# Rope scores of two key blocks in the two row halves of TensorE's array

### Which function is being tuned?

```python
def apply_rope(t, cos, sin):
    t1, t2 = jnp.split(t, 2, axis=-1)
    return jnp.concatenate([t1 * cos - t2 * sin, t1 * sin + t2 * cos], axis=-1)

q_rope = apply_rope(q_rope, cos[:, :, None, :], sin[:, :, None, :])
k_rope = apply_rope(k_rope_raw, cos, sin)
s = (jnp.einsum('bqhd,bkhd->bhqk', qn, k_nope)
     + jnp.einsum('bqhr,bkr->bhqk', qr, k_rope)).astype(jnp.float32) * scale
mask = pq[:, None, :, None] >= positions[:, None, None, :]
p = jax.nn.softmax(jnp.where(mask, s, neg), axis=-1)
return jnp.einsum('bhqk,bkhd->bqhd', p.astype(v.dtype), v)
```

### Which lines change?

The queries are rotated in full before the scores: VectorE writes the cosine and the sine products of two heads into two tiles, GpSimd adds them into the queries, and VectorE copies each head's 64 rows into the other half of the partitions. The rotated key is written once and copied into the other half. The scores are computed in units of two steps (the last step of a head alone): the no-rope passes of both over 128 rows, then the rope pass of the first in rows 0 to 63 and of the second in rows 64 to 127. The weighted values of a unit follow the scores of the next unit. The early chunks of the next group follow the scores of the last unit. One work tile shares its place with the squares.

```diff
-NB = 16
-Q_LEFT = {8: 5, 9: 9, 10: 13, 11: 14, 12: 15, 13: 16}
+NB = 20
+Q_LEFT = {8: 5, 9: 11, 10: 17, 11: 18, 12: 19, 13: 20}
...
+                for pair in range(2):
+                    gp.wait_ge(v_second, NB * n + Q_LEFT[9 + pair])
+                    gp.tensor_tensor(out=qr[:, pair, :], in0=qcos[:], in1=qsin[:], op=ALU.add).then_inc(g_rope, 1)
...
-                for s in range(4 * nst + 3):
-                    if s < 4 * nst:
...
-                        for kb, q0, at, width in steps_of(n)[i]:
-                            pe.matmul(banks[bank][:, at:at + width], lhsT=Kn[:, h, kb * 128:(kb + 1) * 128],
-                                      rhs=qn[:, h, q0:q0 + width], start=True, stop=False)
-                            m = pe.matmul(banks[bank][:, at:at + width], lhsT=kdup[:, kb * 128:(kb + 1) * 128],
-                                          rhs=qr[:, h, q0:q0 + width], start=False, stop=True)
-                        m.then_inc(p_score, 1)
-                    if s >= 3:
-                        weighted_values(n, (s - 3) // nst, (s - 3) % nst)
-
-                    if n + 1 < NG and s >= 4 * nst - 2:
-                        early_chunk(n + 1, s - 4 * nst + 2)
+                def rope_rows(h, lo):
+                    return qr[lo:lo + 64, h // 2 + (0 if 64 * (h % 2) == lo else 2), :]
+
+                def nope_scores(s):
+                    h, i = s // nst, s % nst
+                    if s == 0:
+                        pe.wait_ge(a_chunk, NA * n + act_no(17) + 1)
+                        pe.wait_ge(v_second, NB * n + Q_LEFT[11])
+                        pe.wait_ge(v_dup, 4 * n + 1)
+                    elif s == 3:
+                        pe.wait_ge(v_second, NB * n + Q_LEFT[13])
+                    elif s >= 4:
+                        pe.wait_ge(a_exp, STEP0[n] + s - 3)
+                    if i == 0 and h:
+                        pe.wait_ge(v_dup, 4 * n + h + 1)
+                    for kb, q0, at, width in steps_of(n)[i]:
+                        pe.matmul(banks[s % 4][:, at:at + width], lhsT=Kn[:, h, kb * 128:(kb + 1) * 128],
+                                  rhs=qn[:, h, q0:q0 + width], start=(at > 0 or width == TG), stop=False, skip_group_check=True)
+
+                def rope_scores(s, lo):
+                    h, i = s // nst, s % nst
+                    for kb, q0, at, width in steps_of(n)[i]:
+                        m = pe.matmul(banks[s % 4][:, at:at + width], lhsT=kdup[lo:lo + 64, kb * 128:(kb + 1) * 128],
+                                      rhs=rope_rows(h, lo)[:, q0:q0 + width], start=False, stop=True, skip_group_check=True)
+                    m.then_inc(p_score, 1)
+
+                units = [u for h in range(4) for u in [(h * nst + i, h * nst + i + 1) for i in range(0, nst - 1, 2)]
+                         + [(h * nst + nst - 1,)]]
+                for u, unit in enumerate(units):
+                    for s in unit:
+                        nope_scores(s)
+                    for side, s in enumerate(unit):
+                        rope_scores(s, 64 * side)
+                    if u:
+                        for s in units[u - 1]:
+                            weighted_values(n, s // nst, s % nst)
+                if n + 1 < NG:
+                    early_chunk(n + 1, 0)
+                    early_chunk(n + 1, 1)
+                weighted_values(n, 3, nst - 1)
+                if n + 1 < NG:
+                    for i in range(2, 5):
+                        early_chunk(n + 1, i)
...
+                ve.tensor_tensor(out=kdup[0:64, t0:t0 + TG], in0=scrX[0:64, :], in1=tabu[0:64, :], op=ALU.add).then_inc(v_kr, 1)
+                ve.wait_ge(v_kr, NKR * n + 3)
+                ve.tensor_copy(out=kdup[64:128, t0:t0 + TG], in_=kdup[0:64, t0:t0 + TG]).then_inc(v_kr, 1)
...
                 for a in range(2):
-                    rows = bank[64 * a:64 * a + 64, :]
-                    ve.tensor_tensor(out=qr[0:64, 2 * pair + a, :], in0=rows, in1=tabT[0:64, :], op=ALU.mult).then_inc(v_second, 1)
-                    ve.tensor_tensor(out=qr[64:128, 2 * pair + a, :], in0=rows, in1=tabT[64:128, :],
+                    lo = 64 * a
+                    if a == 0 and (n or pair):
+                        ve.wait_ge(g_rope, 2 * n + pair)
+                    ve.tensor_tensor(out=qcos[lo:lo + 64, :], in0=bank[lo:lo + 64, :], in1=tabT[0:64, :], op=ALU.mult).then_inc(v_second, 1)
+                    ve.tensor_tensor(out=qsin[lo:lo + 32, :], in0=bank[lo + 32:lo + 64, :], in1=tabT[64:96, :],
                                      op=ALU.mult).then_inc(v_second, 1)
+                    ve.tensor_tensor(out=qsin[lo + 32:lo + 64, :], in0=bank[lo:lo + 32, :], in1=tabT[96:128, :],
+                                     op=ALU.mult).then_inc(v_second, 1)
+
+            def double_queries(n, pair):
+                for a in range(2):
+                    lo = 64 * a
+                    ve.wait_ge(g_rope, 2 * n + pair + 1)
+                    ve.tensor_copy(out=qr[64 - lo:128 - lo, 2 + pair, :], in_=qr[lo:lo + 64, pair, :]).then_inc(v_dup, 1)
...
                 rope_queries(n, 0)
                 n_win = window(n, 2, 1, n_win)
+                double_queries(n, 0)
                 rope_queries(n, 1)
                 query(n, 1)
                 if tg == 0:
                     n_win = window(n, 0, 2, n_win)
                 query(n, 2)
+                double_queries(n, 1)
                 query(n, 3)
...
-        cols[p, 1] = 0.25 if p < 64 else 0.0
+        cols[p, 1] = 0.25 if p < 64 else 0.5 if p < 96 else 0.0
```

More of the change, by code:

```diff
@@ L36 @@
 NS = 14
-NB = 16
-Q_LEFT = {8: 5, 9: 9, 10: 13, 11: 14, 12: 15, 13: 16}
+NB = 20
+Q_LEFT = {8: 5, 9: 11, 10: 17, 11: 18, 12: 19, 13: 20}
+NKR = 4
 CHUNK, SECOND = 0, 1
@@ L142, in build_nc @@
         tabu = sb("tabu", [128, TG], F32)
+        qsin = sb("qsin", [128, TG], F32)
         qn_flat = sb("qn", [128, 4 * TG], BF16)
@@ L163, in build_nc @@
         mv = sb("mv", [128, 4, 2], F32)
-        spare = sb("spare", [128, 1024], BF16)
+        qcos = tabu
+        spare = sq_bf[:].rearrange("p c t -> p (c t)")[:, 1024:2048]
         ident = mats_bf[:, 0, :]
@@ L215, in build_nc @@
         v_second = sem("v_second")
+        v_dup = sem("v_dup")
         v_rs = sem("v_rs")
@@ L225, in build_nc @@
         g_mask = sem("g_mask")
+        g_rope = sem("g_rope")
         x_t = x.rearrange("s (g t p) d -> (s g) t p d", t=4, p=128)
@@ L254, in sync_program @@
                 if n + 1 < NG:
-                    sp.wait_ge(v_kr, 6 * n + 4)
+                    sp.wait_ge(v_kr, NKR * n + 3)
                     sp.dma_start(out=posi, in_=pos_g[n + 1:n + 2, :].broadcast_to([128, TG])).then_inc(d_pos, 16)
@@ L378, in bank_left @@
                     if kind == CHUNK and i == KR_AT:
-                        pe.wait_ge(v_kr, 6 * n + 1)
+                        pe.wait_ge(v_kr, NKR * n + 1)
                     elif kind == CHUNK:
@@ L531, in moments @@
                     act.wait_ge(a_ln, 16 * n + 4 * tt + 1)
-                    act.activation(out=spare[:], in_=xres[:, tt, :], func=AF.Square, bias=mv[:, tt, 0:1], scale=1.0,
+                    act.activation(out=spare, in_=xres[:, tt, :], func=AF.Square, bias=mv[:, tt, 0:1], scale=1.0,
                                    accum_out=mv[:, tt, 1:2]).then_inc(a_ln, 1)
@@ L584, in scalar_program @@
                                    scale=SCALE).then_inc(a_exp, 1)
-                    if n + 1 < NG and s >= 4 * nst - 2:
-                        early_chunk(n + 1, s - 4 * nst + 2)
                 if n + 1 < NG:
-                    for i in range(2, EARLY):
+                    for i in range(EARLY):
                         early_chunk(n + 1, i)
@@ L639, in roped_key @@
                 ve.tensor_tensor(out=scrX[:], in0=banks[bank_of(CHUNK, KR_AT)][:], in1=tabT[:], op=ALU.mult).then_inc(v_kr, 1)
-                ve.wait_ge(v_kr, 6 * n + 1)
+                ve.wait_ge(v_kr, NKR * n + 1)
                 ve.tensor_copy(out=tabu[0:64, :], in_=scrX[64:128, :]).then_inc(v_kr, 1)
[L642 to L651, removed]
+                ve.wait_ge(v_kr, NKR * n + 2)
+                ve.tensor_tensor(out=kdup[0:64, t0:t0 + TG], in0=scrX[0:64, :], in1=tabu[0:64, :], op=ALU.add).then_inc(v_kr, 1)
+                ve.wait_ge(v_kr, NKR * n + 3)
+                ve.tensor_copy(out=kdup[64:128, t0:t0 + TG], in_=kdup[0:64, t0:t0 + TG]).then_inc(v_kr, 1)
             def window(n, g, k, n_win):
```

### What did one profiled run look like?

The page is one execution under the profiler, slowest core; times in us unless marked ns, Lnnn a source line. Parts: engine busy times, 40 slices in busy tenths (PEclk is TensorE's granted clock), DMA queues, the critical chain, the costliest instruction groups (busy, mean ns, idle before and its releaser), DMA issues.

```text
span 1345.0 us, 25620 instructions; the slowest of 8 cores (1341.1 to 1345.0 us)
## 1 busy us (share of the span) xinstructions
PE 1278.8 (95%) x7817; PEld 671.3 (50%) x7968; DVE 776.1 (58%) x1432; ACT 787.1 (59%) x1569; POOL 168.1 (12%) x305
## 2 busy tenths in 40 slices
PE   4789999999998999999998999999999899999996
PEld 1444545546544454554644455464554445455463
DVE  0557656373386847456258666727437575654825
ACT  2245655657645475765864556575665456566493
POOL 3011110200203030020111102010020201101000
PEclk9899999999999999999999999999999999999999
DMA  9953334041241404223034232403304142330301
GB/s 159 224 130 79 87 64 103 5 121 42 28 138 26 135 7 105 60 55 112 1 64 102 64 103 48 118 2 94 72 5 122 41 108 58 77 89 1 126 2 63
DMA packets 28499, 102.17 MB, mean 76 GB/s; under 512 B 3536, under 2 KB 3664, under 8 KB 27600
## 3 DMA queue, kind: packets, MB, share of 16 engines
q1 hardware_dynamic: 22320, 77.64, 19.4%
q0 software_dynamic: 6048, 22.87, 11.7%
HBM read 89.82 MB, written 33.55 MB: 92 GB/s over the span
## 4 chain that ended last, share of the span: by engine, by line
PE 89%; DVE 3%; DMA 3%; issue 2%; ACT 1%; POOL 1%; DVEq 0%; ACTq 0%; POOLq 0%; SPq 0%
PE pb L340 37%; PE pb L502 17%; PE pb L427 9%; PE pb L467 8%; PE pb L465 7%; PE pb L370 5%; PE pb L364 2%; PE pb L360 2%; DMA w_in_bf<-w_in 1%; DMA Vaug<-w_ut 1%; ACT pT L583 1%; PE pb L484 1%; DVE on L786 1%; PE pb L331 1%; DVE qr L729 0%
## 5 line engine op out<-in xcount | busy, mean ns | idle before, releaser
L340 PE MATMUL pb<-xT,w_in_bf 128*128 128x512 bf16 x2370 | 554.7, 382 | 33.4 <-DMA xT<-x_tr 15.4
L340 PEld LDWEIGHTS pb<-xT,w_in_bf 128*128 128x128 bf16 x2432 | 235.2, 98 | 303.9 <-issue 38.4
L583 ACT ACTIVATE pT<-pb 128x512 bf16<-128x512 f32 (+1 forms) x576 | 316.2, 574 | 40.3 <-PE pb L467 13.7
L502 PE MATMUL pb<-w_out_bf,yT 128*128 128x512 bf16 x1007 | 223.1, 379 | 4.4 <-DVE yT L804 2.1
L427 PEld LDWEIGHTS pb<-Vaug,pT 128*128 128x128 bf16 x2176 | 166.8, 98 | 116.6 <-issue 14.4
L427 PE MATMUL pb<-Vaug,pT 128*128 128x129 bf16 x2176 | 218.1, 221 | 5.0 <-POOL pT L311 4.1
L467 PE MATMUL pb<-qr,kdup 128*128 128x512 bf16 (+3 forms) x640 | 215.3, 348 | 2.9
L784 DVE RECIPROCAL rs<-pb 128x2 f32<-128x2 f32 x128 | 21.7, 170 | 320.2 <-PE pb L427 309.1
L465 PE MATMUL pb<-qn,Kn 128*128 128x512 bf16 (+3 forms) x585 | 200.9, 344 | 0.0
L315 POOL TENSOR_SCALAR_AFFINE_SELECT pT<-pT 128x128 bf16<-128x128 bf16 x128 | 45.7, 358 | 998.5 <-ACT pT L583 998.5
L502 PEld LDWEIGHTS pb<-w_out_bf,yT 128*128 128x128 bf16 x1024 | 97.7, 97 | 120.7 <-issue 6.9
(11 more groups left out here) (93 smaller groups left out, 1147.8 us busy)
## 6 DMA issues: line engine op xcount, KB each, us to landing
xres<-x SPq DMA_DIRECT2D x64, 512.0 KB, 8.5
out<-xres SPq DMA_DIRECT2D x63, 512.0 KB, 2.7
xT<-x_tr POOLq DMA_DIRECT2D x32, 512.0 KB, 9.1
scrX<-positions SPq DMA_DIRECT2D x16, 256.0 KB, 9.5
w_in_bf<-w_in POOLq DMA_DIRECT2D x2, 1024.0 KB, 39.3
w_out_bf<-w_out POOLq DMA_DIRECT2D x1, 2048.0 KB, 70.1
Vaug<-w_ut SPq DMA_DIRECT2D x1, 2048.0 KB, 17.7
Kn<-w_uq SPq DMA_DIRECT2D x1, 1536.0 KB, 34.3
```

The lines of the kernel that those rows point to most:

```text
L340: m = pe.matmul(banks[bank][:], lhsT=w_in_bf[:, ORDER[i], kc, :], rhs=xT[:, n % 2, kc, :], start=(kc == 0), stop=(kc == 7))
L502: m = pe.matmul(banks[RING[k]][:], lhsT=yT[:, c, tt * 128:(tt + 1) * 128], rhs=w_out_bf[:, c, half * 512:(half + 1) * 512], start=(c == 0) ...
L583: act.activation(out=pT[:, step % 4, c0:TG], in_=banks[s % 4][:, c0:TG], func=AF.Exp, scale=SCALE).then_inc(a_exp, 1)
```

### How long did it take before?

| what | value |
|---|---|
| time, median of 3 runs | 1345.33 us |
| profiled execution, its time | 1346.01 us |
| profiled execution, its span on the slowest core | 1345.0 us |
| TensorE matmuls, busy | 1278.8 us (95%) |
| ScalarE, busy | 787.1 us (59%) |
| VectorE, busy | 776.1 us (58%) |
| GpSimd, busy | 168.1 us (12%) |
| TensorE's share of the chain that ended last | 89% |
| no-rope and rope score passes on that chain (lines 465 and 467) | 7% and 8% |
| weighted values on that chain (line 427) | 9% |

### Did it help?

The kernel now needs 12.3% more time.

The changed kernel takes 1507.68 us against 1345.33 us, or 162 us more; the ratio is 1.123, 95% interval 1.113 to 1.132. Runs in the chip's slower state are left out of every ratio; of the four runs before these were two, at 1370.74 and 1599.59 us. The profiled execution took 1508.11 us, its span is 1507.1 us, and the mean granted clock of TensorE fell from 0.993 to 0.953.

A forecast was written before the change was run, and what follows sets the result against it. The prediction took TensorE, busy for 95% of the span, to set the end. Its terms summed to 1345 - 55 + 20 + 51 + 40 = 1401 us; it predicted 1400 us, range 1355 to 1445.

The forecast's parts named there:

- The gain of the half rows: Score stage: of two 0.22 us rope passes one runs beside the other, 256 pairs a core, at most 55 us less.
- the changes between full and half rows: Score units on TensorE: two changes each, up to 0.16 us a change; none in the sum, up to 40 us in the range.
- Inner pairs, held back by the exponentials: Score stage: two exponentials take up to 1.2 us, so a pair saves about 0.1 us, giving back 20 us on 192 pairs.
- The ends of the heads: Diagonal pair: exponentials and mask outlast the quarter-size unit behind it, about 0.8 us a head, 51 us on 64 heads.
- The start of the scores: Ahead of first score and last query: VectorE's added products and copies cost some 2.5 us a group, 40 us in all.

### Why was the prediction wrong in size?

The prediction was 1400 us, between 1355 and 1445; the time is 1507.68 us. Slower was right, 55 us more was not: it is 162 us more. (A unit, below, is two steps of a head, whose rope passes run in the two halves of the array's rows; a head's last step is a unit alone.) The main cause is time in which TensorE stands still or runs at half clock around the scores: 93 us from the rotation's work on VectorE and GpSimd (63 us of waits, 30 us of low clock) and 63 us at the heads' ends, where the values follow their scores too closely. The half rows gain nothing to set against it: they cost 8 us. A ladder of runs from the kernel before to the changed one splits it:

| kernel | us | step |
|---|---|---|
| before | 1345.6 | |
| units of two steps, rope passes over all 128 rows, values two units late (with six tiles of exponentials), VectorE's work on the queries as before (four products a pair, no addition, no copies) | 1342.7 | -3 |
| the same with rope passes in half rows | 1351.1 | +8 |
| that with values only one unit late (four tiles) | 1414.3 | +63 |
| that with the rotation on VectorE and GpSimd, and TensorE kept busy in the waits by throwaway passes | 1477.4 | +63 |
| the changed kernel, waits left empty | 1507.7 | +30 |

Each row adds one part to the row above it; with full rows in place of half rows the step from two units to one counts 61 us.

**The gain of the half rows (step that failed).** The prediction took the 256 pairs of rope passes, which run side by side, at the most they could give, 55 us less. It put the changes between full and half rows at nothing in the sum, with up to 40 us for them in the range alone. Its reason was only that they fall partly inside the waits; its own bound of 0.16 us a change, for two changes in each of 320 units, is 102 us, more than the gain. The two passes do run together, but each change costs about 0.1 us: a unit lasts 1.32 us with half rows and 1.32 us with full ones. On 64 single steps the changes are paid for nothing. Measured: 8 us more instead of 55 less, 63 us of the miss.

**Inner pairs, held back by the exponentials, 20 us.** The prediction had an inner pair (one ahead of the diagonal) lose half of its gain to the wait for two exponentials. There was no gain to lose: at full clock the inner units read in the traces show no wait, and they last as long as two steps did before, 1.32 us, so that the exponentials have the time they had. Measured: nothing. Whether they would hold back a shorter unit is not shown.

**The ends of the heads, 51 us.** Right in mechanism and nearly in size. The prediction allowed 0.8 us a head, because the diagonal pair's exponentials and masks need longer than the one small unit behind the pair; the traces show the values waiting for these masks. With the values two units late instead of one the time fell from 1403.8 to 1342.7 us with full rows, and from 1414.3 to 1351.1 us with half rows: 61 and 63 us.

**The start of the scores, 40 us.** Right in mechanism, too small. The prediction allowed 2.5 us a group for VectorE's added products and copies ahead of the first score and of the last query. Measured, with TensorE kept busy in the waits so that its clock stays up, the rotation costs 1477.4 - 1414.3 = 63 us: 3.1 us a group ahead of the first score, 0.8 us for the last query behind it. Two parts were not counted. While GpSimd's addition ran, a VectorE instruction ahead of the wait took 1.50 us in the fourth group, whose trace was read, and 0.69 us in the same group of the kernel before:

```profile
304.38 0.69 DVE L685 SCALAR_TENSOR_TENSOR yT<-ubuf,pws 128x512 bf16<-128x512 f32 x1
```

And a score starts about 0.25 us behind the end of the eviction that releases it (it ended at 343.97 and the score began at 344.22 us in that group of the changed kernel), so that of the 1.5 us between the two before only some 1.25 us were to spare.

**The clock, not in the prediction at all.** A wait was priced at its length alone. In the fourth group TensorE, which had stood still for 2.95 us, then ran at a granted clock of 0.50, which is 1.2 GHz, for about 6 us; in one first group of a sequence, where a second wait of 2.2 us follows, from about 453 to 470 us. Filling the waits with passes whose results are thrown away brought the clock from 0.954 back to 0.994 and the time from 1507.7 to 1477.4 us: 30 us. The mean clock alone would have said more: 0.953 against 0.993 of 1507 us is 60 us of full-clock work. The other half fits with waits that a slower TensorE fills. In the group whose scores begin at 707.59 us the clock was still full at the fourth step, and TensorE waited 0.78 us there for the last query; in the fourth group it ran at 0.50 and did not wait there. How much this makes in all was not isolated.

The misses together, 63 - 20 + 12 + 23 + 30, less the 3 us of the ladder's first step, make 105 us of the 107 between the sum of 1401 and the 1508 us measured; the rest is rounding.

The rotation on VectorE and GpSimd by itself, with TensorE's old order and full rows, took 1426.2 us at a clock of 0.969 to 0.976. That confirms that the wait and the low clock need no half row.

### What carries over to other kernels?

Pairing small passes in the halves of the array gained nothing here, where each pair stands between full-row passes: count the changes of mode, about 0.1 us each, against the one pass of 0.22 us saved. Longer runs of passes in one mode were not tried. When the consumer of a stage is moved nearer to its producer, look at the shortest unit at the stage's end, not at the steady state. And a new wait of TensorE costs more than its length when the clock falls with it; a run with throwaway passes in the wait tells the two apart.

### What did the runs show of the hardware?

- A change between passes over 128 and over 64 rows costs about 0.1 us of TensorE's time in either direction: two no-rope passes take 0.53 us up to a half-row pass against 0.43 up to a full-row one, and a half-row pair takes 0.33 us up to the next full-row pass, where one pass takes 0.22. A single half-row pass of 256 columns between full-row passes costs the same two changes: 0.42 us from the no-rope pass to the values against 0.22.
- Behind waits of about 3 us TensorE's clock was 0.50, and in the fourth group it stayed there for 6 us although TensorE worked nearly all that time. With throwaway passes in the wait it was 1.00 there.
- GpSimd's addition of two f32 tiles took 2.23 us where it began 0.12 us behind a VectorE scan with two inputs in SBUF. The scan took its usual 1.28 us, and the VectorE instruction behind it, which reads two tiles of SBUF, 1.50 us instead of 0.69. The next such addition, beside VectorE instructions with one input in PSUM, took 1.27 us. The Trainium skill, GPSIMD Engine Reference (Specifications), says that the two engines share their interfaces to SBUF and contend where VectorE's instruction has two SBUF inputs; the trace agrees.
